# A fused first norm, expert 0's tokens picked ahead of the branch, and 21 weight slots in a one-core hybrid step

**Profile.** The page is one execution under the profiler, slowest core; times in us unless marked ns, Lnnn a source line. Parts: engine busy times, 40 slices in busy tenths (PEclk is TensorE's granted clock), DMA queues, the critical chain, the costliest instruction groups (busy, mean ns, idle before and its releaser), DMA issues.

```text
span 1087.3 us, 13749 instructions
## 1 busy us (share of the span) xinstructions
PE 1004.4 (92%) x5388; PEld 615.0 (57%) x5388; DVE 516.0 (47%) x876; ACT 261.4 (24%) x340; POOL 110.0 (10%) x205
## 2 busy tenths in 40 slices
PE   3999999999999999999999999999998999888763
PEld 3986898598869868989874333333232323222211
DVE  4498889898978997756664011110100111000125
ACT  3433244234414332463320101010100101000002
POOL 3020221023002201200010000000000000000020
PEclk9999999999999999999998999999999999999987
DMA  9672675297438734946586999999999999999993
GB/s 214 193 251 83 221 257 195 76 308 267 135 131 289 253 116 176 291 168 232 205 335 229 405 411 409 409 410 409 409 410 409 409 409 410 410 410 409 410 319 87
DMA packets 117892, 314.72 MB, mean 289 GB/s; under 512 B 8170, under 2 KB 45466, under 8 KB 117808
## 3 DMA queue, kind: packets, MB, share of 16 engines
q1 hardware_dynamic: 101600, 263.95, 65.0%
q0 software_dynamic: 15952, 49.37, 13.7%
q10 hardware_dynamic: 272, 0.47, 0.2%
HBM read 288.98 MB, written 25.49 MB: 289 GB/s over the span
## 4 chain that ended last, share of the span: by engine, by line
PE 59%; SPq 15%; DVE 11%; DMA 8%; ACT 3%; issue 2%; POOL 0%; DVEq 0%; ACTq 0%
PE bank L842 35%; PE bank L903 15%; SPq L596 14%; DVE lo L1277 3%; PE bank L950 3%; DVE cT L1583 2%; PE bank L883 2%; DMA wslot<-in_w_up_dram 2%; DMA y_back<-y_slots,early_slot 2%; DMA wslot<-in_w_down_dram 2%; DMA wslot<-in_w_gate_dram 2%; DMA x_in<-in_x_prompt_dram 1%; PE bank L910 1%; PE bank L1158 1%; DVE st L1727 1%
## 5 line engine op out<-in xcount | busy, mean ns | idle before, releaser
L903 PE MATMUL bank<-wslot,xg 128*64 128x512 f32 x1024 | 238.4, 602 | 17.0 <-DMA wslot<-in_w_gate_dram 8.7
L842 PE MATMUL bank<-xT_hi,hi 128*128 128x336 f32 x512 | 166.1, 324 | 3.1 <-DVE lo L1277 1.7
L842 PE MATMUL bank<-xT_hi,lo 128*128 128x336 f32 x512 | 163.7, 320 | 0.0
L842 PE MATMUL bank<-xT_lo,hi 128*128 128x336 f32 x512 | 163.6, 320 | 0.0
L1905 DVE COPY xg<-bank 128x512 f32<-128x512 f32 (+1 forms) x17 | 11.0, 659 | 319.9 <-PE bank L883 319.9
L1277 DVE TENSOR_TENSOR lo<-raw,hi 128x2048 fp32r<-128x2048 f32 x56 | 128.2, 2290 | 70.3 <-ACT hi L1272 34.9
L903 PEld LDWEIGHTS bank<-wslot,xg 128*64 128x64 f32 x1024 | 68.9, 137 | 159.8 <-issue 125.2
L1272 ACT ACTIVATE hi<-raw 128x2048 fp32r<-128x2048 f32 x47 | 90.0, 1914 | 194.8 <-PE bank L842 175.1
L903 PE MATMUL bank<-wslot,hT 128*64 128x512 f32 x512 | 119.8, 609 | 16.7 <-DMA wslot<-in_w_down_dram 16.7
L1583 DVE SCALAR_TENSOR_TENSOR cT<-W,vec,cT 128x336 f32<-128x336 f32 x240 | 118.5, 560 | 0.0
L842 PEld LDWEIGHTS bank<-xT_hi,hi 128*128 128x128 f32 x512 | 98.6, 193 | 4.0 <-DVE lo L1277 2.0
(11 more groups left out here) (292 smaller groups left out, 1165.4 us busy)
## 6 DMA issues: line engine op xcount, KB each, us to landing
wslot<-in_w_gate_dram SPq DMA_DIRECT2D x64, 1024.0 KB, 18.5
wslot<-in_w_up_dram SPq DMA_DIRECT2D x64, 1024.0 KB, 18.9
wslot<-in_w_down_dram SPq DMA_DIRECT2D x64, 1024.0 KB, 18.6
raw<-in_w_in_dram SPq DMA_DIRECT2D x40, 1024.0 KB, 6.3
st<-in_state_ret_dram POOLq DMA_DIRECT2D x32, 512.0 KB, 4.8
out_dram<-st POOLq DMA_DIRECT2D x32, 512.0 KB, 4.4
raw<-in_w_ret_o_dram SPq DMA_DIRECT2D x8, 1024.0 KB, 5.8
raw<-in_w_conv_o_dram SPq DMA_DIRECT2D x4, 1024.0 KB, 5.0
```

Of the source, the lines that this page charges most:

```text
L842: i = pe.matmul(out, a, b, start=s, stop=e)
L903: last = pe.matmul(out[LOW * n:LOW * n + LOW, :], x[:, 2 * q + i, 0:LOW], w[:, i, n, :], start=q == 0 and i == 0, stop=q == 3 and i == 1)
```

**Starting point.**

- time, median of 3 runs: 1085.73 us (1085.12 to 1086.03)
- profiled execution, own time: 1089.05 us
- its span: 1087.3 us
- busy: PE, DVE, ACT, POOL: 1004.4, 516.0, 261.4, 110.0 us
- DMA, mean over the span: 314.72 MB, 289 GB/s
- chain that ended last, by engine: PE 59%, SPq 15%, DVE 11%, DMA 8%
- weight units, issue to landing: median 18.5 to 18.9 us, 1024 KB each

**Reference program.**

```python
x = _layernorm(alpha * x + mixed, ln1_g, ln1_b)
x = _layernorm(alpha * x + _moe(x, w_router, ...), ln2_g, ln2_b)

def _moe(x, w_router, b_router, w_gate, w_up, w_down):
    probs = softmax(x @ w_router + b_router)             # 336 tokens, 16 experts in 4 groups
    gsel = argmax(max over each group of probs)
    vals, idx = top_k(probs of that group, 2)
    gates = one_hot(eidx) weighted by vals / sum(vals)
    for e in range(16):
        he = silu(xt @ w_gate[e]) * (xt @ w_up[e])       # each weight 1024 x 1024
        y = y + gates[:, e:e + 1] * (he @ w_down[e])
```

**Modification.** The first norm's scaling, gain and bias become three fused operations on VectorE (one over the whole row, then one for each half), the bias no longer goes to GpSimd, and the transposes wait for halves. The router's matmuls wait for half of the transposed tile. The picks of expert 0, their matmuls, the transposes and the copies move ahead of the branch (`PICK`), and picks are computed before the counts; the order of experts is computed right after the counts. Filler matmuls (`keep_warm`) are 1, 1, 1 ahead of the logits (before 2, 1, 1), and 3 ahead of the picks. The slots are 21 (before 19): one of the new addresses is that of x1T, and this unit, the 21st, is issued in the branch, after the order; the other 20 before it. To make room, tiles are merged (`xs`, `sgt` and `h_tok` into `mid`; `wide_a`, `wide_b` and `xs_wide` into `wide_t`), and others lie in the cosine and sine table, `vec` and `csum`, which are not used any more by then.

```diff
-                   + [raw_at + 8192 * i for i in range(6)] + [m_at, phase, ln_at])
+                   + [raw_at + 8192 * i for i in range(6)] + [m_at, cT_at + 16384, cT_at + 24576, ln_at, x1T_at])
         NSLOT = len(slot_at)
...
+        PICK = Stage(X1T, ["5s0", "6x0"])
+        MOE = Stage(PICK, MNAMES, NE)
...
+        EARLY = NSLOT - 1
...
                 else:
-                    sp.wait_ge(x1_ready, NT)
+                    sp.wait_ge(x1_ready, 2 * NT)
                 alone(sp, waits_met)
                 expert_unit(i)
...
-            for i in range(4, NSLOT):
+            for i in range(4, EARLY):
                 early_unit(i)
...
-                for i in range(NSLOT, len(ORDER)):
+                for i in range(EARLY, len(ORDER)):
...
-                    sp.wait_ge(group_done, read_last(i - NSLOT))
+                    if i >= NSLOT:
+                        sp.wait_ge(group_done, read_last(i - NSLOT))
...
-            for t in range(NT - 1):
-                pool.wait_ge(x1_scaled, t + 1)
-                pool.tensor_tensor(x1[:, t, :], x1[:, t, :], ln_bc[:, 1, :], ALU.add).then_inc(x1_ready, 1)
...
             def router(t):
-                keep_warm((2, 1, 1)[t])
-                for n in (2 * t, 2 * t + 1):
-                    pe.wait_ge(evac[X1T.bank[f"xt{n}"]], X1T.used(f"xt{n}") + 1)
+                keep_warm(1)
                 room(X1T, f"log{t}", 0)
...
+                for k in range(KT):
+                    if k % 4 == 0:
+                        pe.wait_ge(*took(X1T, f"xt{2 * t + k // 4}"))
+                    last = pe.matmul(out[0:TT, 0:NE], x1T_f[:, k, t * TT:(t + 1) * TT], wr_sb[:, k, :], start=k == 0, stop=k == KT - 1)
...
             last.then_inc(group_done, 1)
+            keep_warm(3)
+
+            def pick(stage, e, p):
+
+                pe.wait_ge(picks_ready, NT + e)
+                room(stage, f"s{e}", 0)
+                for t in range(NT):
+                    for n in range(2):
+                        last = pe.matmul(bank[5][LOW * n:LOW * n + LOW, :], p[:, t, 0:LOW], x1[:, t, 512 * n:512 * n + 512], start=t == 0, stop=t == NT - 1)
+                last.then_inc(group_done, 1)
...
+            pick(PICK, 0, picks)
             keep_warm(2)
+            pick_turn(PICK, 0)
             pe.wait_ge(most_ready, 1)
...
+            def first_norm(t):
+                link(dve.bn_stats(lnst[:, t, 6:12], x1[:, t, 512:1024]))
+                link(dve.bn_aggr(lnmv[:, t, 0:2], lnst[:, t, 0:12]))
+                link(dve.tensor_scalar(lnmv[:, t, 2:3], lnmv[:, t, 1:2], EPS, None, ALU.add))
+                dve.reciprocal(lnmv[:, t, 2:3], lnmv[:, t, 2:3]).then_inc(rv_ready, 1)
+                link(dve.scalar_tensor_tensor(x1[:, t, :], x1[:, t, :], lnmv[:, t, 0:1], ln_bc[:, 0, :], ALU.subtract, ALU.mult))
+                dve.wait_ge(rstd_done, NORMS + 1 + t + 1)
+                for n in range(2):
+                    c = slice(512 * n, 512 * n + 512)
+                    dve.scalar_tensor_tensor(x1[:, t, c], x1[:, t, c], lnmv[:, t, 3:4], ln_bc[:, 1, c], ALU.mult, ALU.add).then_inc(x1_ready, 1)
...
+            link(dve.tensor_copy(rank[:, :], b[0:TT, 0:NT * NE].rearrange("p (t e) -> p e t", e=NE)[:, 0, :]))
+            dve.wait_ge(*took(X1T, "row"))
+            for t in range(NT):
+                dve.tensor_scalar(picks[:, t, :], row[:, 0:LOW], rank[:, t:t + 1], gt[:, 7, t, 0:1], ALU.is_equal, ALU.mult).then_inc(picks_ready, 1)
             link(dve.tensor_scalar(cnt[:, :], b[0:TT, NT * NE:(NT + 1) * NE], float(CAP - LOW), None, ALU.add))
```

More of the change, by code:

```diff
@@ L197, in program @@
         high = [0]
+        start = {}
         def sb(name, shape, dt=f32):
@@ L201, in sb @@
             t = nc.alloc_sbuf_tensor_at(name, shape, dt, offset=base[0])
+            start[name] = base[0]
             base[0] += (size + 31) // 32 * 32
@@ L287, in program @@
         x1T_at = persistent + 4 * KT * T
+        tail_of_slot = x1T_at + 8192
         raw_at = x1T_at + 4 * KT * T
@@ L305, in program @@
         gt = sb("gt", [TT, 8, NT, NE])
-        gs = sb("gs", [TT, 8, NT])
         gg = sb("gg", [TT, NT, NG])
         iota_r = sb("iota_r", [TT, NT, NE])
-        row = sb("row", [TT, CAP])
         most = sb("most", [TT, 1])
-        most_i = sb("most_i", [TT, 1], mybir.dt.int32)
         rank = sb("rank", [TT, NT])
[L313 to L317, removed]
         cnt = sb("cnt", [TT, NE])
@@ L321, in program @@
         order_f = sb("order_f", [TT, SORTED])
-        order_i = sb("order_i", [TT, SORTED], mybir.dt.int32)
         big = sb("big", [TT, SORTED])
         first_row = sb("first_row", [TT, NE])
+        assert base[0] <= x1T_at
+        yo = [at("yo0", tail_of_x, [128, 512]), at("yo1", tail_of_slot, [128, 512])]
+        assert tail_of_slot + 2048 <= raw_at
+        base[0] = cT_at + 4 * 8192
         last_w = sb("last_w", [TT, 2, NT])
@@ L332, in program @@
         mmv = sb("mmv", [TT, NT, 4])
-        assert base[0] <= phase
-        base[0] = phase + 8192
-        yo = sb("yo", [128, 2, 512])
         assert base[0] <= phase + 4 * NT * D
         base[0] = c_at + 5 * 8192
-        sgt = sb("sgt", [128, 512])
+        mid = sb("mid", [128, 512])
         picks = at("picks", c_at + 5 * 8192, [TT, NT, LOW])
@@ L350, in program @@
         xg = sb("xg", [128, 2, KT, CAP])
-        base[0] = x1T_at
-        wide_b = sb("wide_b", [128, 512])
-        picks_back = sb("picks_back", [TT, NT, 2, LOW])
[L355 to L359, removed]
+        row = sb("row", [TT, CAP])
+        gs = sb("gs", [TT, 8, NT])
+        order_i = sb("order_i", [TT, SORTED], mybir.dt.int32)
+        most_i = sb("most_i", [TT, 1], mybir.dt.int32)
+        base[0] = start["tab"] + 4 * TB["cos"][0]
+        wide_t = sb("wide_t", [128, 512])
+        picks_back = sb("picks_back", [TT, NT, 2, LOW])
+        assert base[0] <= start["tab"] + 4 * TB["mean"][0]
+        pk = at("pk", start["vec"], [TT, NT, CAP])
+        back = at("back", start["csum"], [128, T])
+        assert CAP * NT <= H * NVQ
         mhi = at("mhi", raw_at, [128, MH, 2048], f32r)
@@ L405, in program @@
         MNAMES += [x for n in range(2) for x in [f"-dp{n}{t}" for t in range(NT)] + [f"Pd{n}{t}" for t in range(NT)]]
-        MOE = Stage(X1T, MNAMES, NE)
+        PICK = Stage(X1T, ["5s0", "6x0"])
+        MOE = Stage(PICK, MNAMES, NE)
         def wide(e):
@@ L432, in expert_groups @@
             return names + ([f"7h{e}"] + down(e) if e == NE - 1 else [])
-        GAT = Stage(X1T, ["5s0", "6x0"] + sum((expert_groups(e) for e in range(NE)), []))
+        GAT = Stage(PICK, sum((expert_groups(e) for e in range(NE)), []))
         FIN = Stage(GAT, ["2f00", "4f01", "5f10", "6f11", "0f20", "1f21"])
@@ L500, in program @@
         s_xres, s_ln, s_ln2, s_wrt = sem("s_xres"), sem("s_ln"), sem("s_ln2"), sem("s_wrt")
-        x1_scaled = sem("x1_scaled")
         x1_ready, x1hi_ready, x1lo_ready = (sem(n) for n in ("x1_ready", "x1hi_ready", "x1lo_ready"))
@@ L649, in _ @@
             with sp.Else():
-                for i in range(NSLOT):
+                for i in range(EARLY):
                     sp.wait_ge(w_full[i], 16)
@@ L780, in _ @@
             pool.dma_start(new_conv_sample[0, :, 0:CW - 1 - NI, :], state_conv[0, :, NI:CW - 1, :]).then_inc(moved_up, 16)
-            pool.wait_ge(s_ln, 32)
-            for t in range(NT - 1):
-                pool.wait_ge(x1_scaled, t + 1)
-                pool.tensor_tensor(x1[:, t, :], x1[:, t, :], ln_bc[:, 1, :], ALU.add).then_inc(x1_ready, 1)
             pool.wait_ge(group_done, WOUT.done("w12"))
@@ L789, in _ @@
             i.then_inc(iota_ready, 1)
-            pool.wait_ge(x1_ready, NT)
+            pool.wait_ge(x1_ready, 2 * NT)
             pool.wait_ge(moved_up, 16)
@@ L812, in _ @@
                     for n in range(2):
-                        pool.dma_start(to[:, 512 * n:512 * n + 512], yo[LOW * n:LOW * n + LOW, e % 2, :]).then_inc(yo_stored, 16)
+                        pool.dma_start(to[:, 512 * n:512 * n + 512], yo[e % 2][LOW * n:LOW * n + LOW, :]).then_inc(yo_stored, 16)
                         stored += 16
@@ L819, in _ @@
                         for n in range(2):
-                            pool.dma_start(to[:, 512 * n:512 * n + 512], wide_b[32 * n:32 * n + 32, :]).then_inc(yo_stored, 16)
+                            pool.dma_start(to[:, 512 * n:512 * n + 512], wide_t[32 * n:32 * n + 32, :]).then_inc(yo_stored, 16)
                             stored += 16
@@ L873, in t_unit @@
                         first, last = half == 0 and k == 0, half == 1 and k == 3
-                        xs = slice(t * TT, (t + 1) * TT)
-                        mms += [(out, xh[:, kk, xs], wh[:, k, :], first, False), (out, xh[:, kk, xs], wl[:, k, :], False, False),
-                                (out, xl[:, kk, xs], wh[:, k, :], False, last)]
+                        mid = slice(t * TT, (t + 1) * TT)
```

(105 more changed lines are left out.)

**Forecast.** Expert weight transfers, not TensorE, were taken to bound the kernel. Gains of 5.1 + 1.9 + 2.8 + 1.0 = 10.8 us, less 1 us for the 21st unit, gave 1076.0 us, range 1073.3 to 1080.5.

**Outcome.** The kernel now needs 0.94% less time.

| | before | after |
|---|---|---|
| median | 1085.82 us (1085.12 to 1086.03, 4 runs) | 1076.64 us (1075.38 to 1078.44, 4 runs) |
| ratio after to before, 95% interval | | 0.9906 (0.9885 to 0.9927) |
| profiled execution: time, span | 1089.05, 1087.3 us | 1075.38, 1073.6 us |
| DMA, mean over the span, 314.72 MB | 289 GB/s | 293 GB/s |

The account below looks back on a forecast made before the run.

Parts of the forecast that it names:

- The weight stream bounds the experts: Expert stage, 640 to 1000 us: transfers at 410 GB/s bound the kernel, not TensorE; only shortening the stream's stop shortens the run.
- Two more slots: Weight stream ahead of the refills: 21 slots instead of 19 let two more units run into the hole, 5.1 us.
- Computing the picks: Ahead of expert 0: picks of 0.77 us started some 1.9 us late behind counting; now they go first.
- The clock gives 2.8 us: Expert 0's twelve pick matmuls: 5.39 us at clock 0.52 become 2.58 us, as filler and earlier picks close TensorE's wait.
- Waiting by halves in the router: Router, ahead of expert 0: its matmuls wait for half the transposed tile, perhaps 1 us gained.
- The 21st unit waits for the branch and the order of the experts: Last prefetched weight unit: it waits for the branch and the sorted order, so 1 us is taken off the gain.
- The hole is 11.5 us wide: Weight stream, 580 to 595 us: three stretches at 103, 2 and 179 GB/s waste about 3.7, 5.0 and 2.8 us.
- The merged tiles add waits only where TensorE has slack: Experts: merged staging tiles cost nothing; if instead about 0.5 us in 16 experts, 1092 us. Slower had chance 0.04.
- the tail keeps its time: End of the kernel: the tail, like the earlier stages, was to take as long as before.

**Why the prediction was right.**

The kernel was forecast at 1076.0 us and took 1076.64. The main cause of the gain is that a hole in the stream of expert weights was filled. Where the prefetched units (1 MB of weights each) ran out and the refills began, the DMA engines lost 12.3 us, counted at the 410 GB/s of the full stream; after the change they lose 1.5 us there, 10.8 us less. The median fell by 9.2 us, the ratio puts it at 7.9 to 12.5.

- **The weight stream bounds the experts, so what shortens the hole shortens the run.** Right. From 640 to 1000 us both kernels move 410 GB/s with every DMA engine busy. With the parts undone one by one, the hole and the time went together: with 19 slots again the hole was 6.8 us and the time 0.0043 of the run (4.7 us) longer than with the whole change; with expert 0's picks put back behind the counts and the branch, 6.5 us and 0.0052 (5.6 us); with both put back, 10.6 us and no gain left (ratio to the kernel before 0.9997). The Trainium skill's "HBM Reference" (Specifications) bears on this rate: it puts a core that streams alone at about 425 GB/s, above the share of about 358 that it gives each core when two stream. The trace of this one-core kernel agrees: 410 GB/s, above that share.
- **Two more slots give two units of 2.56 us, 5.1 us.** Right: with 19 slots put back alone the hole was 5.2 us larger. TensorE's start did not move with them: expert 0's first weights are read 6.30 us behind the ranks' matmuls with 19 slots and with 21.
- **Computing the picks (the one-hot matrix that gathers expert 0's tokens) ahead of the counts gives 1.9 us.** Right: the picks' matmuls begin 1.39 us behind the ranks' instead of 3.23, 1.84 us less.
- **The clock gives 2.8 us, since filler matmuls and earlier picks close TensorE's wait.** The size was right (the picks' twelve matmuls took 5.39 us before and 2.73 after), the reason half right. With the picks put back late and 5 fillers ahead of them, the clock stayed at full and the hole was 2.8 us smaller than with 2 fillers; so a fallen clock cost that much of the hole, though the two times, 1.8 us apart, don't resolve it. But with the picks early, leaving the filler out altogether changed nothing: TensorE waited 1.12 us, the clock stayed at full and the kernel took 1076.62 us. In the change itself it was the shorter wait, not the filler.
- **Waiting by halves in the router gives perhaps 1 us.** The size was nearly right, but the cause is not separated: with the first norm and the router's waits both put back, the way from the first transposes to the ranks was 0.8 us longer and the hole 0.9 us larger. How much of this is the fused norm and how much the halves no run shows, and the times don't resolve it (ratio 0.9917 with this part put back, against 0.9906).
- **The 21st unit waits for the branch and the order of the experts; 1 us is lost.** Not confirmed. That unit was issued at 579.85 us, while the stream still ran at 410 and, from 580 to 581 us, 418 GB/s. The 1.5 us that are left are several dips between 581 and 591 us, down to 234 GB/s in one of them, while the refills begin; whether the late unit has a part in the first of them no run shows. Without this deduction the forecast gain would have been 10.8 us, which is what the hole lost; with it 9.8. The medians give 9.2 and the ratio 7.9 to 12.5, so the times can't tell the two apart, and how near the forecast came is in part luck.
- **The hole is 11.5 us wide, and the sum of 10.8 just fits in.** Slightly short: behind the three nearly silent stretches the stream ran at 351 GB/s for 5 us more, so the hole was 12.3 us: the 10.8 that were filled and the 1.5 that were left.
- **The merged tiles add waits only where TensorE has slack; the tail keeps its time.** Right as far as it shows. TensorE waits 1.4 us for the merged tile of the hidden values, as for the separate one before. With slots and picks put back and the merged tiles kept, the way from the first transposes to the issue of the last weight unit was 1.6 us shorter than before, with a hole 1.7 us smaller; the ratio to the kernel before was 0.9997 (0.9984 to 1.001), so by the times the tiles, beside the norm's gain of 0.8 us, cost no more than some 1.9 us. From the last unit's issue to the end it is 59.1 us before and 58.5 after.

**What to carry to other kernels.**

Where a later stage is bound by transfers, look for the moment when its stream stops, and measure the hole in microseconds at the stream's own rate; here each change was worth as much of the hole as it filled, be it another buffer or an earlier first reader, and the terms added up to nearly the whole hole. Work that the first consumer waits for belongs ahead of bookkeeping that only the later ones need. When two executions differ in stretches that the change doesn't touch, an amount measured inside one execution is a better account than the difference of spans.

**What the runs showed of the hardware.**

TensorE's clock fell to its lower level, 0.50 of full (1.2 of 2.4 GHz), in or just behind a wait of 2.29 us; ahead of the wait stood 4.56 us of fillers, a gap of 0.32 us, the ranks' matmuls and 1.1 us of fillers. This was so in all three profiled executions with that wait: the next twelve matmuls took 5.39 us in the kernel before and with the picks put back late, and 4.49 us with picks and slots put back. In the five with a shorter wait in the same place the clock stayed at full, and they took 2.73 to 2.80 us: 1.12 and 0.99 us in two of them, and no gap between the matmuls in the other three (with the whole change only the load of the first picks waited, 0.33 us). Each kernel was profiled in one execution only. That the clock has just these two levels is what the Trainium skill's "TensorE: Matmul & The Clock Gate" (What's actually happening) states. The traces agree: the windows that read 0.52, 0.60 or 0.72 are stretches that hold both.

The stream doesn't always come back at its full rate after the hole: in the kernel before it ran at 351 GB/s from 595 to 600 us, and at 354 with slots and picks put back, 0.7 us of loss that a count of the silent stretches alone leaves out. With the picks alone put back it was at 399 GB/s in the first full stretch behind the hole.
